# Convolution mixer: fifth channel tile shared by VectorE and TensorE, last tile, norm and output products by token halves

**Profiler page.** How to read it: one execution, slowest core, us unless ns; L and a number is a source line. 1 busy time by engine, 2 the same in 40 slices (tenths; PEclk the granted TensorE clock), 3 DMA queues, 4 the chain that set the end, 5 groups by cost and what they waited for, 6 DMA issues and landing times.

```text
span 3361.5 us, 52044 instructions
## 1 busy us (share of the span) xinstructions
PE 3228.4 (96%) x19601; PEld 2822.9 (84%) x19601; DVE 1935.4 (58%) x2853; ACT 1629.7 (48%) x2425; POOL 207.0 (6%) x261
## 2 busy tenths in 40 slices
PE   6999999999999999999999999999999999999999
PEld 5977988977898977897987897779788887987797
DVE  5556555655555654655655656565465566655663
ACT  4445444435444535544545545544454455545552
POOL 1011001000001000101000102000000000002100
PEclk9999999999999999999999999999999999999999
DMA  6554655643555643465654564435544550555364
GB/s 200 188 173 144 193 188 179 190 157 94 160 191 175 194 157 113 157 193 166 208 190 148 177 194 147 137 113 188 181 134 155 188 176 14 187 187 164 112 202 150
DMA packets 413166, 551.69 MB, mean 164 GB/s; under 512 B 33936, under 2 KB 263392, under 8 KB 412992
## 3 DMA queue, kind: packets, MB, share of 16 engines
q1 hardware_dynamic: 409248, 536.10, 49.8%
q0 software_dynamic: 2912, 10.48, 1.0%
q10 hardware_dynamic: 832, 2.74, 0.2%
HBM read 548.15 MB, written 1.05 MB: 163 GB/s over the span
## 4 chain that ended last, share of the span: by engine, by line
PE 86%; DVE 9%; ACT 3%; issue 1%; DMA 1%; POOL 0%; SPq 0%; DVEq 0%; ACTq 0%
PE G L796 15%; PE G L800 15%; PE G L797 15%; PE G L897 11%; PE G L898 11%; PE G L899 11%; DVE ring_lo_sb L1888 4%; PE T L772 2%; PE S L983 1%; PE O L1011 1%; DVE act_hi_sb L1902 1%; DVE act_lo_sb L1912 1%; PE G L1291 1%; ACT ring_hi_sb L1394 1%; DVE x_sb L2062 0%
## 5 line engine op out<-in xcount | busy, mean ns | idle before, releaser
L1888 DVE TENSOR_TENSOR ring_lo_sb<-ring_sb,ring_hi_sb 128x1024 fp32r<-128x1024 f32 (+1 forms) x996 | 1203.0, 1225 | 629.9 <-ACT ring_hi_sb L1394 611.1
L1394 ACT ACTIVATE ring_hi_sb<-ring_sb 128x1024 fp32r<-128x1024 f32 (+1 forms) x1028 | 1056.8, 1044 | 692.8 <-DMA ring_sb<-ffn_w_down 223.9
L897 PE MATMUL G<-act_hi_sb,ring_hi_sb 128*128 128x256 f32 x3136 | 874.6, 279 | 0.0
L898 PE MATMUL G<-act_lo_sb,ring_hi_sb 128*128 128x256 f32 x3136 | 871.9, 278 | 0.0
L899 PE MATMUL G<-act_hi_sb,ring_lo_sb 128*128 128x256 f32 x3136 | 871.2, 278 | 0.0
L796 PE MATMUL G<-ring_hi_sb,hid_hi_sb 128*128 128x512 f32 x1456 | 582.5, 400 | 13.1 <-DVE hid_hi_sb L1921 6.5
L897 PEld LDWEIGHTS G<-act_hi_sb,ring_hi_sb 128*128 128x128 f32 x3136 | 588.9, 188 | 0.4 <-DVE ring_lo_sb L1888 0.4
L899 PEld LDWEIGHTS G<-act_hi_sb,ring_lo_sb 128*128 128x128 f32 x3136 | 588.4, 188 | 0.0
L898 PEld LDWEIGHTS G<-act_lo_sb,ring_hi_sb 128*128 128x128 f32 x3136 | 588.1, 188 | 0.0
L797 PE MATMUL G<-ring_lo_sb,hid_hi_sb 128*128 128x512 f32 x1456 | 578.3, 397 | 0.0
L800 PE MATMUL G<-ring_hi_sb,hid_lo_sb 128*128 128x512 f32 x1248 | 493.1, 395 | 0.0
(11 more groups left out here) (264 smaller groups left out, 2628.3 us busy)
## 6 DMA issues: line engine op xcount, KB each, us to landing
ring_sb<-ffn_w_gate_up SPq DMA_DIRECT2D x704, 256.0 KB, 4.0
ring_sb<-ffn_w_down SPq DMA_DIRECT2D x352, 256.0 KB, 3.7
ring_sb<-mlp_w_up SPq DMA_DIRECT2D x256, 256.0 KB, 3.7
ring_sb<-mlp_w_down SPq DMA_DIRECT2D x256, 256.0 KB, 3.7
ring_sb<-a_w_in SPq DMA_DIRECT2D x48, 256.0 KB, 4.0
ring_sb<-sb_w_in SPq DMA_DIRECT2D x48, 256.0 KB, 4.0
ring_sb<-moba_w_in SPq DMA_DIRECT2D x48, 256.0 KB, 4.1
ring_sb<-w_mem_kv SPq DMA_DIRECT2D x32, 256.0 KB, 4.2
```

The costliest lines, as they stand in the source:

```text
L897: mm(dst, hi, act_hi[:, kt, :], start=(kt == 0 and f == 0), stop=False, skip_group_check=True)
L898: mm(dst, hi, act_lo[:, kt, :], start=False, stop=False, skip_group_check=True)
L1394: fn(ring_hi[:, s_, :, 0:w], ring[:, s_, :, 0:w], ACT.Copy).then_inc(hi_ready, 1)
L1888: v.tensor_tensor(ring_lo[:, s_, :, 0:w], ring[:, s_, :, 0:w], ring_hi[:, s_, :, 0:w], ALU.subtract).then_inc(lo_ready, 1)
```

**Timings so far.**

- median of 3 runs: 3362.69 us (3359.71 to 3362.84)
- the profiled execution's own time: 3363.23 us
- its span: 3361.5 us
- TensorE busy over the span: 3228.4 us (96%)
- VectorE busy over the span: 1935.4 us (58%)
- ScalarE busy over the span: 1629.7 us (48%)
- mean granted TensorE clock: 0.988 of full speed

**Computes.**

```python
SEQ, D_MODEL, CONV_WIDTH = 256, 1024, 31
# inputs of the stage: conv_w_in (1024 x 2048), conv_dw_w (31 x 1024), conv_dw_b, conv_ln_g, conv_ln_b (1024), conv_w_out (1024 x 1024)
h = _rms_norm(x, attn_norm[i])
y = _conformer_conv_mixer(h, conv_w_in[j], conv_dw_w[j], conv_dw_b[j],
                          conv_ln_g[j], conv_ln_b[j], conv_w_out[j])
# in the mixer: gated linear unit of h @ conv_w_in; causal depthwise convolution of 31 taps plus conv_dw_b;
# layer norm over the 1024 channels with conv_ln_g, conv_ln_b; SiLU; @ conv_w_out
x = x + y.astype(x.dtype)
```

**Change tried.** The fifth tile (k = 4) gets its first 10 taps from VectorE, added to what TensorE computes for taps 10 to 30. The last tile (k = 7) is computed for tokens 0 to 127 and then for tokens 128 to 255, each with its own eviction. Mean, centring, squares, factor, SiLU and halves are done for one token half and then for the other, and their steps are interleaved on each engine. The output products do all eight k for the first half and then all eight for the second; before, they did k = 0, 1 for both halves and then k = 2 to 7 for both.

```diff
+SHARED = 10
 DIAGS = 16
...
-        conv_sums = [S[:, 0, :], O[:, 0, :], G[:, 0, 0, 0:SEQ], G[:, 1, 0, 0:SEQ]]
-
-        diag_groups = [(k, i, min(DIAGS, CONV_W - i)) for k in range(CONV_PE, KT) for i in range(0, CONV_W, DIAGS)]
+        conv_sums = [S[:, 0, :], O[:, 0, :], G[:, 0, 0, 0:SEQ]]
+        conv_halves = [G[:, 1, t, 0:P] for t in range(TT)]
+
+        diag_groups = []
+        for k in range(CONV_PE, KT):
+            first = SHARED if k == CONV_PE else 0
+            middle = first + -(-(CONV_W - first) // 2)
+            diag_groups += [(k, first, middle), (k, middle, CONV_W)]
```

On TensorE:

```diff
+                half_taps(0, at_a, 0, cut_).then_inc(mix_full, 1)
+                pe.wait_ge(diag_ready, at_b + 1)
+                half_taps(0, at_b, cut_, CONV_W).then_inc(mix_full, 1)
+                mean(0)
+                half_taps(1, at_a, 0, cut_)
+                sums(0)
+                half_taps(1, at_b, cut_, cut_ + 8)
+                spread_out(0)
+                half_taps(1, at_b, cut_ + 8, CONV_W).then_inc(mix_full, 1)
+                mean(1)
                 n = c["unit"]
-                for ks in (range(2), range(2, KT)):
-                    for t in range(TT):
...
+                for t in range(TT):
+                    pe.wait_ge(g_taken[t], c["g"])
+                    ts = slice(t * P, (t + 1) * P)
+                    for k in range(KT):
+                        if k % 2 == 0:
+                            pe.wait_ge(mix_ready, c.up("mix"))
+                        if t == 0:
+                            unit_split(n + k)
+                        for h in range(2):
+                            hi_products(G[:, t, h, :], HID_PAIR, k, ts, (n + k) % RING, h, HALF, k == 0)
+                            last = lo_product(G[:, t, h, :], HID_PAIR, k, ts, (n + k) % RING, h, HALF, k == KT - 1)
+                        if t == TT - 1:
+                            last.then_inc(unit_used, 1)
+                        elif k == KT - 1:
                             last.then_inc(first_done, 1)
+                        elif k == 2:
+                            sums(1)
+                        elif k == 4:
+                            spread_out(1)
```

On ScalarE:

```diff
+                    diagonal(2)
+                    summed(CONV_PE)
+                    ahead(c["unit"] + RING)
+                    diagonal(3)
+                    diagonal(4)
+                    summed(CONV_PE + 1)
+                    diagonal(5)
+                    diagonal(6)
+                    summed(CONV_PE + 2)
+                    diagonal(7)
+                    summed(KT - 1, 0)
+                    squares(0)
+                    link(fn(conv_out[:, 0, 0:1], ident[:, 0:1], ACT.Silu))
+                    factor(0)
+                    silus(0, 0)
+                    summed(KT - 1, 1)
+                    silus(0, 1)
+                    squares(1)
+                    silus(0, 2)
+                    silus(0, 3)
+                    factor(1)
+                    for p_ in range(KT // 2):
+                        silus(1, p_)
```

On VectorE:

```diff
-                taps(two, 0, CONV_W)
+                taps((*two, CONV_PE), 0, SHARED)
+                taps(two, SHARED, CONV_W)
                 summed()
...
+                centre(0)
+                ahead(c["unit"] + RING - 1)
+                deviation(0)
+                scaled(0, 0)
+                scaled(0, 1)
+                halves(0, 0)
+                scaled(0, 2)
+                scaled(0, 3)
+                halves(0, 1)
                 ahead(c["unit"] + RING)
...
+                centre(1)
+                halves(0, 2)
+                halves(0, 3)
+                deviation(1)
+                scaled(1, 0)
+                scaled(1, 1)
                 for p_ in range(KT // 2):
...
+                    halves(1, p_)
                     if p_ + 2 < KT // 2:
-                        scaled(p_ + 2)
...
+                        scaled(1, p_ + 2)
```

More of the change, by code:

```diff
@@ L529, in last_of @@
                 return OUT_K[kind] - early_out(kind)
+            if kind == "conv":
+                return OUT_K[kind]
             return last_group({"ffn": FF1 // P, "mlp": FF2 // P, **OUT_K}[kind])
@@ L1283, in taps @@
                     pe.wait_ge(g_taken[k % 2], g + k // 2 + 1)
[L1284 to L1288, removed]
+                    if k == CONV_PE + 2:
+                        pe.wait_ge(g_taken[0], g + 3)
+                    for at in (2 * (k - CONV_PE), 2 * (k - CONV_PE) + 1):
                         pe.wait_ge(diag_ready, at + 1)
-                        for tap in range(first, first + n_taps):
-                            last = mm(conv_sums[k - CONV_PE], diags[:, at % 2, tap - first, :],
-                                      conv_in[:, k, tap:tap + SEQ], start=(tap == 0), stop=(tap == CONV_W - 1))
+                        _, first, end = diag_groups[at]
+                        for tap in range(first, end):
+                            last = mm(conv_sums[k - CONV_PE], diags[:, at % 2, tap - first, :], conv_in[:, k, tap:tap + SEQ],
+                                      start=(tap == diag_groups[at - at % 2][1]), stop=(tap == CONV_W - 1))
@@ L1293, in taps, with half_taps @@
                         last.then_inc(mix_full, 1)
[L1295 to L1300, removed]
-                    return last
+                def half_taps(t, at, first, end):
+                    k, begin, _ = diag_groups[at]
+                    for tap in range(first, end):
+                        last = mm(conv_halves[t], diags[:, at % 2, tap - begin, :],
+                                  conv_in[:, k, t * P + tap:t * P + tap + P], start=(tap == 0), stop=(tap == CONV_W - 1))
+                    return last
@@ new lines, in mean @@
+                def mean(t):
+                    ts, bank = slice(t * P, (t + 1) * P), t_open(c["T"])
+                    one, two = CONV_VECTOR
+                    if t == 0:
+                        prepared()
+                        pe.wait_ge(conv_ready, KT - 1 - CONV_PE)
+                    for k in (*one, *range(CONV_PE + 1, KT - 1)):
+                        mm(bank[:, 0:P], ones, conv_acc[:, k, ts], start=(k == one[0]), stop=False)
+                    if t == 0:
+                        prepared()
+                    for k in (*two, CONV_PE):
+                        mm(bank[:, 0:P], ones, conv_acc[:, k, ts], start=False, stop=False)
+                    pe.wait_ge(conv_ready, KT - CONV_PE + t)
+                    mm(bank[:, 0:P], ones, conv_acc[:, KT - 1, ts], start=False, stop=True).then_inc(t_full, 1)
+                    c.up("T")
@@ new lines, in sums, with spread_out @@
+                def sums(t):
+                    bank = t_open(c["T"])
+                    for a_ in range(2):
+                        pe.wait_ge(squares_in, 2 * t + a_ + 1)
+                        for k in range(4):
+                            last = mm(bank[:, 0:1], hid_cols[:, a_, k, t * P:(t + 1) * P], ones[:, 0:1],
+                                      start=(a_ + k == 0), stop=(a_ + k == 4))
+                    last.then_inc(t_full, 1)
+                    c.up("T")
+                def spread_out(t):
+                    bank = t_open(c["T"])
+                    pe.wait_ge(spread, t + 1)
+                    mm(bank[:, 0:P], ones, nrm[:, t, 0:P], start=True, stop=True).then_inc(t_full, 1)
+                    c.up("T")
@@ L1303, in conv @@
                 for k in range(CONV_PE, KT - 1):
                     taps(k)
[L1305 to L1316, removed]
-                        for t in range(TT):
-                            last = mm(bank[:, t:t + 1], hid_cols[:, a_, k, t * P:(t + 1) * P], ones[:, 0:1],
-                                      start=(a_ + k + t == 0), stop=(a_ + k == 4), skip_group_check=True)
@@ L1320, in conv @@
[L1320 to L1326, removed]
-                n = c["unit"]
-                for ks in (range(2), range(2, KT)):
[L1329 to L1342, removed]
@@ new lines, in conv @@
+                at_a, at_b = len(diag_groups) - 2, len(diag_groups) - 1
+                cut_ = diag_groups[at_b][1]
+                for t in range(TT):
+                    pe.wait_ge(g_taken[1], g + 3 + t)
+                pe.wait_ge(diag_ready, at_a + 1)
+                half_taps(0, at_a, 0, cut_).then_inc(mix_full, 1)
[3 more added lines that the diff above has]
+                half_taps(1, at_a, 0, cut_)
@@ new lines, in conv @@
+                sums(0)
[3 more added lines that the diff above has]
+                mean(1)
+                n = c["unit"]
+                for t in range(TT):
+                    pe.wait_ge(g_taken[t], c["g"])
[3 more added lines that the diff above has]
+                            pe.wait_ge(mix_ready, c.up("mix"))
+                        if t == 0:
+                            unit_split(n + k)
[5 more added lines that the diff above has]
+                        elif k == KT - 1:
@@ L1790, in _ @@
                     n, ch, tb = c["unit"], c["chunk"], c["T"]
```

(98 more changed lines are left out.)

**Estimate beforehand.** TensorE bounds the convolution mixer. Products starting 10.8 us earlier and 2.5 us of clock, less about 2 us for second sums and spread and one or two 2 us waits: together about 9 us, so 3354 us, range 3348.5 to 3360.

**Effect.** Change in run time: -0.18%.

The changed kernel takes 3360.88 us (median of 20 runs, 3351.76 to 3368.17). The kernel before, run again beside it, takes 3366.32 us (median of 20, 3359.55 to 3375.9). The ratio is 0.9982, with a 95% interval of 0.9973 to 0.9990: a gain of about 6 us, by the medians 5.4 us. The same program spreads over some 16 us from run to run, so the two profiled executions, with spans of 3361.5 us before and 3361.7 us after, say nothing about the gain by their totals. The work ahead of the change already shows the spread: the first tap matmul starts at 2766.9 us before and at 2774.2 us after, though nothing was changed ahead of the convolution stage.

What follows compares the result with a forecast made beforehand.

Steps and rivals of the forecast that it cites:

- What bounds the stage: Convolution mixer: TensorE never idles in the taps (2766.8 to 2824.1), then mostly waits in a chain of short norm steps.
- Sharing the fifth tile, 4.3 us: Convolution taps: 10 taps of the fifth tile leave TensorE, 10 x 0.426 = 4.3 us.
- VectorE's extra operations: Convolution taps: VectorE gains 10 operations of 475 ns, 4.8 us, free because it idled 17.4 us before centring.
- ScalarE's diagonals hold TensorE up by 6 us: Convolution taps: 93 diagonals at 388 ns, with evictions and splits 39.7 us; TensorE idles some 6 us for them.
- The norm chain beside the second half's taps, first product 10.8 us earlier: After the first half's mean: its norm steps run beside the second half's taps; products start at 2827.4, not 2838.2.
- The one or two waits of about 2 us inside the products: Output products: TensorE waits once or twice, about 2 us each, for squares and factor behind VectorE's queue.
- the rival in which they cost nearly the full price: Last tile and products: 128-column matmuls cost nearly as much as 256-column; half taps 7 us more, waits 5; 3365 us.
- The return to the full clock: Output products: the first dozen ran at granted clock 0.50; starting at the full clock brings 2.5 us back.
- The next stage gains nothing more and loses little: Stage after the convolution: ring slot release relative to the products' end stays as it is from the third unit on.

**Why the prediction was wrong.**

The prediction was 3354 us, 8.7 us below the 3362.69 us that the kernel before had been timed at, with a range of 3348.5 to 3360. Measured were 3360.88 us, 0.9 us above the range, and 5.4 us below the kernel before, which itself came out at 3366.32 us over 20 runs, the first three among them. So 3.6 of the 6.9 us between forecast and measurement come from the level of the runs. That level wanders: 31 other runs of the kernel before had a median of 3362.42 us. The rest, 3.3 us, is that the gain itself is smaller than forecast. The distances below are counted inside each trace from the first tap matmul of the convolution. "The opening of the next stage" is the stretch from the transposes of its first token half to those of its second.

**What bounds the stage: right.** The prediction took TensorE as the limit, without a gap in the taps and then in a chain of short waits at half clock, and the profile before shows that. After, TensorE is busy from the first mean to the last product, at a granted clock of 1.00.

**Sharing the fifth tile, 4.3 us: nearly right.** With the sharing alone taken out, the first output product came 3.9 us later, and the kernel lost its gain (ratio 1.0001). VectorE's extra operations cost nothing, as forecast: it still waited 4.1 us for the first mean.

**ScalarE's diagonals hold TensorE up by 6 us: mis-sized.** 3.3 us were measured (0.65, 1.29 and 1.37 us). The 388 ns recorded for one diagonal were taken as its price, but sixteen of them span 4.79 us, 0.30 us each: a recorded duration overlaps with the next one. Against that stood an underestimate, since ScalarE makes four weight splits among them (3.88 us) and not two. The sharing is not what brought the larger two of these waits: without it they were 1.82 and 1.37 us.

**The norm chain beside the second half's taps, first product 10.8 us earlier: right.** It comes 11.9 us earlier. The one or two waits of about 2 us inside the products did not occur. Half taps cost 0.112 us an instruction (32 in 3.57 us, from 2822.88 to 2826.45 us), about half of the 0.216 us of a full one (62 in 13.39 us), so the rival in which they cost nearly the full price did not come about. The return to the full clock was put at 2.5 us; before, the products took 24.4 us where 96 at 0.233 us are 22.4, so 2.0 us were there to be had. At the end of the products the kernel was 11.8 us ahead, about 3 us more than forecast. This hid part of the miss in the next step.

**"The next stage gains nothing more and loses little": the step that failed, and the main cause of the small gain.** The opening of the next stage takes 21.2 us instead of 13.9, so 7.3 of the 11.8 us are given back there. The prediction's reason looked at when the slots of the weight ring are released, and not at when VectorE splits the weights. The change also altered what the engines split ahead of the convolution's residual, from two units of the next stage's weights to none. VectorE then idled 9.6 us and had four splits to do between the high and the low part of the next stage's input (`act_hi`, `act_lo`), while GpSimd did two of its own. VectorE's four took 8.97 us, TensorE waited 2.17, 1.26 and 1.23 us for them, and its granted clock stood at 0.50 for most of that time. Three runs show this as the cause:

- With only the two units' splits no longer made early, and nothing else of the change, the kernel before took 8.97 us for the same four splits and 7.1 us longer to that place (3368.90 us, ratio 1.0024, 1.0004 to 1.0044).
- With three of VectorE's splits moved into its idle time in the changed kernel, the opening took 13.5 us, and the kernel was 12.3 us ahead of before at its end. Its timed runs (3351.17 us, ratio 0.9981, 0.9961 to 1.0000) are too scattered to confirm that size.
- With only GpSimd's two splits held back until VectorE had done its four, the four took 4.62 us and the opening 16.3 us (3354.61 us, ratio 0.9985, 0.9967 to 1.0003).

So of the 7.7 us between the openings of 21.2 and 13.5 us, 4.9 went with GpSimd's splits running beside VectorE's, and 2.8 us are the place in the queue. Of the 4.9 (rounded), the traces put 4.4 on the delay of the splits and some 0.6 on the lower clock. That GpSimd's splits also brought the clock down is not shown.

The sum, in distances of the traces: 3.9 us from sharing the fifth tile, 8.0 us from token halves and their order, 7.3 us given back, 4.5 us left (both sides rounded); the timed runs say 5.4 us by the medians. One stage further on the trace distance is 5.1 us. Runs of this length spread too much to place what is left of the difference.

**What to carry to other kernels.**

When a change moves work earlier, follow the helper engines past the end of the stage: their queue is in program order, and what they used to do in a wait that is now gone, or in front of a step that moved, lands in front of something else. A long idle time right before a burst of work that needs only data already there, as VectorE's 9.6 us here, is the sign. Where a kernel's runs spread by more than the effect, count distances inside each trace from an event that both kernels have: here the opening of the next stage came out as 21.1, 21.2 and 21.4 us in three different kernels (the changed one, the one without the shared tile, and the kernel before with the splits made later), while the runs of the changed kernel alone spread over 16 us.

**What the runs showed of the hardware.**

A split (fp32, 128x1024, two inputs in SBUF) takes VectorE 1.16 us when alone (four in 4.62 us); GpSimd's were recorded at 2.4 to 3.4 us. With GpSimd at work beside it, four took VectorE 8.97 us, in three kernels alike, and TensorE's waits end in the pattern of one engine blocking the other. The first two splits pass. GpSimd's two end at 2864.53 and 2867.83 us, and TensorE's waits for VectorE's third and fourth end at 2865.66 and 2868.97 us, each time about one split of 1.1 us later. A VectorE operation with one input in PSUM was not held up: in the kernel before, `x_sb<-G,x_sb` took 1.21 us at 2870.01 us, while GpSimd's two splits ran (2866.11 to 2872.37 us), and the split that VectorE started next, at 2871.37 us, took 2.08 us. The Trainium skill, page "SBUF — State Buffer", section "SBUF: two separate sides", says that a VectorE operation with two SBUF inputs and a GpSimd operation that reads SBUF take a shared port pair as an exclusive lock, held for the whole instruction. The trace agrees: in the kernel after, VectorE's second split ends near 2862.3 us and GpSimd's second at 2867.83 us; VectorE got one split of 1.16 us done in these 5.5 us and was held up for the other 4.4, and 8.97 less 4.62 is 4.35 us.

TensorE's clock did not fall in the same way in like places. In the kernel after it went down near 2862.3 us, when the 0.39 us of a recorded matmul became 0.79 and 0.63; TensorE had been busy for 1.13 of the 3 us to 2861, with a wait of 2.17 us. It was at 0.50 (the 1.2 GHz level) from 2864 to 2870 us. In the columns of the first tables:

```profile
2858.00:2861.00 3.00, 1.13 (x10) 0.80 (x7) 2.27 (x3) 2.04 (x3) 0.00 (x0) 1.00 0.98 358
2861.00:2864.00 3.00, 2.70 (x8) 1.83 (x8) 3.00 (x3) 2.49 (x3) 2.28 (x1) 0.73 0.46 178
2864.00:2867.00 3.00, 1.74 (x4) 1.14 (x4) 3.00 (x2) 0.26 (x1) 3.00 (x2) 0.50 0.00 0
2867.00:2870.00 3.00, 1.77 (x5) 0.86 (x5) 3.00 (x6) 0.00 (x0) 0.83 (x1) 0.50 0.00 0
2870.00:2873.00 3.00, 2.91 (x8) 1.88 (x7) 3.00 (x6) 0.00 (x0) 0.00 (x0) 0.56 0.00 0
```

With GpSimd held back TensorE had the same wait of 2.17 us in the same place, then one of 0.96 us, and its clock stayed at 1.00 throughout:
```profile
2852.00:2855.00 3.00, 1.50 (x11) 1.12 (x9) 1.90 (x3) 2.16 (x3) 0.00 (x0) 1.00 1.03 372
2855.00:2858.00 3.00, 2.34 (x9) 1.51 (x10) 3.00 (x4) 2.51 (x3) 0.00 (x0) 1.00 0.57 215
2858.00:2861.00 3.00, 2.17 (x8) 1.19 (x8) 3.00 (x10) 0.62 (x1) 2.00 (x1) 1.00 0.00 0
```

The fall in the kernel after lies ahead of its second wait, so it is not shown that the engines' collision brought it about; what set it off stays open.
